# One more 16-token slice by gathered rows, and a pairwise layout for the dense activations and gates

**Profile.** How to read it: one execution, slowest core, us unless ns; L and a number is a source line. 1 busy time by engine, 2 the same in 40 slices (tenths; PEclk the granted TensorE clock), 3 DMA queues, 4 the chain that set the end, 5 groups by cost and what they waited for, 6 DMA issues and landing times.

```text
span 3021.0 us, 36556 instructions
## 1 busy us (share of the span) xinstructions
PE 2950.8 (98%) x13699; PEld 2426.1 (80%) x13699; DVE 2002.7 (66%) x3378; ACT 1077.5 (36%) x1652; POOL 914.1 (30%) x598
## 2 busy tenths in 40 slices
PE   8999999999999989999998999999999999999999
PEld 7877787887877765676767887888888889999999
DVE  6678535357788889954674288988422237888887
ACT  4266232223322332223453333339522233333332
POOL 0000000003403200000000049777887417656651
PEclk9999999999999999999999999999999999999999
DMA  6156436554354355533216535659966757999996
GB/s 220 52 182 232 137 106 213 182 198 161 126 175 176 124 191 201 165 117 105 96 38 207 183 119 143 137 142 176 192 140 143 242 176 261 352 367 375 340 370 216
DMA packets 331088, 564.98 MB, mean 187 GB/s; under 512 B 128664, under 2 KB 185112, under 8 KB 330528
## 3 DMA queue, kind: packets, MB, share of 16 engines
q1 hardware_dynamic: 202016, 476.96, 46.4%
q0 software_dynamic: 59392, 67.34, 8.6%
q10 hardware_dynamic: 69504, 18.35, 3.0%
HBM read 489.51 MB, written 140.12 MB: 208 GB/s over the span
## 4 chain that ended last, share of the span: by engine, by line
PE 84%; DVE 9%; POOL 2%; issue 2%; ACT 2%; DMA 0%; ACTq 0%; DVEq 0%; POOLq 0%
PE psum L684 84%; DVE psum L1918 1%; POOL wl L2351 1%; POOL gates_scratch L2371 1%; DVE wl L1542 1%; ACT wh L1122 1%; DVE trig L1637 0%; DVE yb L1754 0%; DVE trig L1640 0%; DVE trig L1642 0%; DVE trig L1639 0%; DVE trigw L1638 0%; DVE trigw L1641 0%; DVE lb L1745 0%; DVE st L1995 0%
## 5 line engine op out<-in xcount | busy, mean ns | idle before, releaser
L1542 DVE TENSOR_TENSOR wl<-ring,wh 128x1024 fp32r<-128x1024 f32 (+2 forms) x424 | 500.6, 1184 | 769.3 <-ACT wh L1122 768.0
L684 PE MATMUL psum<-h_hi,wh 128*128 128x512 f32 x2144 | 856.2, 399 | 32.1 <-DVE h_lo L1686 13.2
L684 PE MATMUL psum<-h_hi,wl 128*128 128x512 f32 x2144 | 849.7, 396 | 0.0
L684 PE MATMUL psum<-h_lo,wh 128*128 128x512 f32 x2144 | 849.6, 396 | 0.0
L1122 ACT ACTIVATE wh<-ring 128x1024 fp32r<-128x1024 f32 (+2 forms) x492 | 504.6, 1028 | 576.2 <-PE psum L684 556.4
L684 PEld LDWEIGHTS psum<-h_hi,wh 128*128 128x128 f32 x2144 | 406.0, 189 | 137.2 <-issue 38.8
L2351 POOL TENSOR_TENSOR wl<-ring,wh 128x1024 fp32r<-128x1024 f32 x68 | 176.0, 2592 | 1100.9 <-ACT wh L1122 1100.9
L684 PEld LDWEIGHTS psum<-h_hi,wl 128*128 128x128 f32 x2144 | 405.6, 189 | 96.0
L684 PEld LDWEIGHTS psum<-h_lo,wh 128*128 128x128 f32 x2144 | 405.9, 189 | 91.5 <-issue 1.7
L2371 POOL DMA_INDIRECT gates_scratch<-picks x256 | 421.8, 1648 | 107.7 <-issue 85.9
L684 PE MATMUL psum<-ews_lo,wh 128*128 128x384 f32 x1024 | 348.1, 340 | 0.0
(11 more groups left out here) (403 smaller groups left out, 3791.3 us busy)
## 6 DMA issues: line engine op xcount, KB each, us to landing
ring<-tables SPq DMA_DIRECT2D x256, 512.0 KB, 4.6
rows_scratch<-tables SPq DMA_DIRECT2D x128, 512.0 KB, 5.1
acts_scratch<-ga SPq DMA_DIRECT2D x128, 256.0 KB, 2.2
abuf<-acts_scratch SPq DMA_DIRECT2D x128, 192.0 KB, 5.8
gbuf<-gates_scratch SPq DMA_DIRECT2D x128, 192.0 KB, 7.1
ring<-w_up SPq DMA_DIRECT2D x44, 512.0 KB, 3.5
ring<-w_modb SPq DMA_DIRECT2D x32, 512.0 KB, 3.5
gates_scratch<-zeros SPq DMA_DIRECT2D x16, 1024.0 KB, 6.8
```

The costliest lines, as they stand in the source:

```text
L684: return nc.tensor.matmul(out, lhsT, rhs, start=first, stop=last, **kw)
L1542: TT(wl, slot(t, 0, size[t]), wh.bitcast(F32), ALU.subtract).then_inc(S("low_by_ve"), 1)
```

**Timings so far.**

| what | value |
|---|---|
| time, median of 3 runs | 3027.34 us (3025.29 to 3028.28) |
| the profiled execution: its own time, its span | 3023.04 us, 3021.0 us |
| granted TensorE clock, mean | 0.993 |
| PE busy / PE weight load / DVE / ACT / POOL | 98% / 80% / 66% / 36% / 30% of the span |
| chain that ended last | PE 84%, DVE 9%, POOL 2% of the span |

**Task.**

```
# 512 tokens, 8 heads, 128 x 128 = 16,384 experts, u_tab and v_tab: 16384 x 1024
scores = einsum('blhcd,hckd->blhck', q, sub_keys)
s_top, i_top = top_k(scores, 16)                   # 16 best keys of each half
cand_s = s_top[..., 0, :, None] + s_top[..., 1, None, :]
best_s, pos = top_k(cand_s, 16)                    # 16 best pairs: experts
gates = softmax(best_s)
act = gelu(einsum('td,thkd->thk', h_blk, u_tab[i_blk]))
out = einsum('thk,thkd->td', gates * act, v_tab[i_blk])
```

**Change tried.** Tokens 368 to 383 move from the dense product to the gathered one: TD becomes 368, and 16 more gathers hold eight packed picks for each of these tokens (128 partitions = 16 tokens x 8 groups). Their sums lie on 128 partitions for 16 tokens and are brought together at the end by 16 small matmuls with a selection matrix. The activations are stored by partition (P, PK, TD), with the last 144 tokens in a second array for the gathers, and SyncE loads activations and gates for two tiles in one transfer each. The scattering of gates on PE and DVE covers 112 tokens instead of 128.

```diff
+SX = 16
+NPICK = P + SX
+TD = T - NPICK
...
-TDS, TG = 2 * P, 32
+TDS, TG = 2 * P, 28
...
-        acts_d = nc.dram_tensor("acts_scratch", (PK, P, T), F32, kind="Internal").ap()
+        acts_d = nc.dram_tensor("acts_scratch", (P, PK, TD), F32, kind="Internal").ap()
+        picked_d = nc.dram_tensor("picked_scratch", (PK, P, NPICK), F32, kind="Internal").ap()
...
-            def gated(b):
-
+            def gated_two(p):
+
+                at, b = slice(2 * p % NV, 2 * p % NV + 2), 2 * p
                 if b >= NV:
-                    sp.wait_ge(S("ew_raw"), b - NV + 1)
-                sp.wait_ge(S(f"act_parked{b % 4}"), 16 * (b // 4 + 1))
-                sp.dma_start(abuf[:, b % NV, :], acts_d[b][:, 0:TD]).then_inc(S(f"gated{b % NV}"), 16)
-                sp.dma_start(gbuf[:, b % NV, :], gates_d[:, b, :]).then_inc(S(f"gated{b % NV}"), 16)
+                    sp.wait_ge(S("ew_raw"), b - NV + 2)
+                for k in (b, b + 1):
+                    sp.wait_ge(S(f"act_parked{k % 4}"), 32 * (k // 4 + 1))
+                sp.dma_start(abuf[:, at, :], acts_d[:, b:b + 2, :]).then_inc(S(f"gated{p % (NV // 2)}"), 16)
+                sp.dma_start(gbuf[:, at, :], gates_d[:, b:b + 2, :]).then_inc(S(f"gated{p % (NV // 2)}"), 16)
...
-                sp.dma_start(acts_d[j], ga4[:, j % 4, :]).then_inc(S(f"act_parked{j % 4}"), 16)
+                sp.dma_start(acts_d[:, j, :], ga4[:, j % 4, 0:TD]).then_inc(S(f"act_parked{j % 4}"), 16)
+                sp.dma_start(picked_d[j], ga4[:, j % 4, TD:T]).then_inc(S(f"act_parked{j % 4}"), 16)
+                if j == SPREAD_AT + 10:
+                    sp.wait_ge(S("picks_ready"), NB + 1)
+                    for q in range(P // SX):
+                        at = slice(q * SX, (q + 1) * SX)
+                        sp.dma_start(wanted[at, :, P:NPICK], t3(picks[:, NB - 2, :], P)[P - SX:P, :, at])\
+                            .then_inc(S("once_loaded"), 16)
...
-                if v + NV < PK:
-                    gated(v + NV)
+                if v % 2 and v + NV < PK:
+                    gated_two((v + NV) // 2)
...
-                            pe.wait_ge(S("rows_summed"), PK + 1)
+                            pe.wait_ge(S("rows_summed"), NPICK + 1)
                         dc = 4 * half + c
-                        last = nc.tensor.transpose(psum[:, dc, TD:T], accs[:, 0, dc * P:(dc + 1) * P], ident[:, :])
+                        at = slice(dc * P, (dc + 1) * P)
+                        for q in range(2):
+                            mm(psum[:, dc, TD:TD + SX], accs[2 + q][:, at], sel, q == 0, q == 1)
+                        last = nc.tensor.transpose(psum[:, dc, TD + SX:T], accs[0][:, at], ident[:, :])
...
-                acc, by = accs[:, k % 2, :], share_of[:, k:k + 1]
-                if k < 2:
+                acc, by = accs[k % 2 + 2 * (k >= P)], share_of[:, k:k + 1]
+                if k % P < 2:
...
-                while added < PK and (added + 1) * (PK - LAG - 2) <= (k + 1 - LAG) * PK:
+                while added < NPICK and (added + 1) * (PK - LAG - 2) <= (k + 1 - LAG) * NPICK:
                     add_row(added)
                     added += 1
...
-            for k in range(NV_ROWS, PK):
-                if k % PICK_GROUP == 0 and k // PICK_GROUP + 1 < PK // PICK_GROUP:
+            for k in range(NV_ROWS, NPICK):
+                if k % PICK_GROUP == 0 and k // PICK_GROUP + 1 < NPICK // PICK_GROUP:
                     pick_acts(k // PICK_GROUP + 1)
                 pick_row(k)
```

More of the change, by code:

```diff
@@ L43 @@
 NV = 6
-TD = T - P
+SX = 16
+NPICK = P + SX
+TD = T - NPICK
 NV_ROWS = 10
 COPY_FROM = 40
-ONCE = {"vecs": 16, "bsrow": 32, "x": 48, "cum": 64, "keys": 96}
+ONCE = {"vecs": 16, "bsrow": 32, "x": 48, "cum": 64, "keys": 96, "packed": 96 + 16 * (P // SX)}
 PICK_GROUP = 16
@@ L415, in build @@
         ews, er = both("ews", B + 2 * NV * TD, NV, TD), ar("er", B + 4 * NV * TD, 2, TD)
-        accs, act_s, share_of = ar("accs", B + 10240, 2, D), *(ar(n, B + 12288 + k * P, 1, P)[:, 0, :] for k, n in
-                                                               enumerate(("act_s", "share_of")))
+        accs = [ar(f"accs{k}", at, 1, D)[:, 0, :] for k, at in enumerate((B + 10240, B + 11264, 4096, 5120))]
+        act_s, share_of = (ar(n, B + 12288 + k * NPICK, 1, NPICK)[:, 0, :] for k, n in enumerate(("act_s", "share_of")))
         vrow = [ar(f"vrow{k}", B + at, 1, D)[:, 0, :] for k, at in
                 enumerate([16400 + D * k for k in range(7)] + [13312 + D * k for k in range(3)])]
-        row_of, act_of = (ar(n, B + 26640 + k * P, 1, P, U32)[:, 0, :] for k, n in enumerate(("row_of", "act_of")))
-        gate_s = ar("gate_s", B + 26896, 1, P)[:, 0, :]
+        wanted = ar("wanted", B + 26640, 3, NPICK)
+        row_of, act_of, gate_s = wanted[:, 0, :].bitcast(U32), wanted[:, 1, :].bitcast(U32), wanted[:, 2, :]
+        sel = ar("sel", B + 26640 + 3 * NPICK, 1, SX)[:, 0, :]
         silu = ar("silu", B + 26000, KD, 2 * MA)
@@ L665, in _ @@
                         sp.wait_ge(S(f"gates_parked{tb}"), 16 * ((TD - TDS) // TG // 2))
-                    for b in range(NV):
-                        gated(b)
+                    for p in range(NV // 2):
+                        gated_two(p)
             for v in range(PK):
@@ L1505, in _ @@
                 if j >= 4:
-                    act.wait_ge(S(f"act_parked{j % 4}"), 16 * (j // 4))
+                    act.wait_ge(S(f"act_parked{j % 4}"), 32 * (j // 4))
                 A(ga4[:, j % 4, :], psum[:, 4 + j % 2, :], ACT.Gelu_apprx_tanh).then_inc(S("ea_ready"), 1)
@@ L2201, in block_picks @@
                 link(v.reciprocal(grec, gsum))
-                to = gate_s if tb == NB - 1 else picks[:, tb, 2 * P:3 * P]
+                to = gate_s[:, 0:P] if tb == NB - 1 else picks[:, tb, 2 * P:3 * P]
                 link(TT(t3(to, TOPK), t3(bexp, TOPK), grec.unsqueeze(2).to_broadcast([P, PH, TOPK]), ALU.mult))
@@ L2212, in block_picks @@
                     link(STT(fa, second, float(P), first, ALU.mult, ALU.add))
-                    link(v.tensor_copy(row_of, fa))
-                    link(TS(fb, fa, float(T), token[:, tb:tb + 1], ALU.mult, ALU.add))
-                    v.tensor_copy(act_of, fb).then_inc(S("picks_ready"), 1)
+                    link(v.tensor_copy(row_of[:, 0:P], fa))
+                    link(TS(fb, fa, float(NPICK), token[:, tb:tb + 1], ALU.mult, ALU.add))
+                    TS(act_of[:, 0:P], fb, float(TD), None, ALU.subtract).then_inc(S("picks_ready"), 1)
             ve.wait_ge(S("one_col_ready"), 3)
@@ L2249, in _ @@
             ve.wait_ge(S("picksT_ready"), 1)
+            first, second = picks[:, NB - 2, 0:P], picks[:, NB - 2, P:2 * P]
+            link(STT(fa, second, float(P), first, ALU.mult, ALU.add))
+            link(TS(fb, fa, float(NPICK), token[:, NB - 2:NB - 1], ALU.mult, ALU.add))
+            link(TS(fb, fb, float(TD), 0.0, ALU.subtract, ALU.max))
+            link(v.tensor_copy(first.bitcast(U32), fa))
+            link(v.tensor_reduce(sel, ident[:, :].rearrange("p (q t) -> p t q", t=SX), AX, ALU.add))
+            v.tensor_copy(second.bitcast(U32), fb).then_inc(S("picks_ready"), 1)
             link(v.tensor_copy(picks_hi[:, 0:P], picksT[:, 2, 0:P]))
@@ L2260, in gated @@
             def gated(b):
-                ve.wait_ge(S(f"gated{b % NV}"), 32 * (b // NV + 1))
+                ve.wait_ge(S(f"gated{b // 2 % (NV // 2)}"), 32 * (b // NV + 1))
                 wait(ve, S("ew_ready"), b - 1)
@@ L2303, in _ @@
                     rest_of_gated(k + 4)
-                while added < PK and (added + 1) * (PK - LAG - 2) <= (k + 1 - LAG) * PK:
+                while added < NPICK and (added + 1) * (PK - LAG - 2) <= (k + 1 - LAG) * NPICK:
                     add_row(added)
                     added += 1
-            assert added == PK
-            ve.wait_ge(S("rows_summed"), PK)
-            TT(accs[:, 0, :], accs[:, 0, :], accs[:, 1, :], ALU.add).then_inc(S("rows_summed"), 1)
+            assert added == NPICK
+            ve.wait_ge(S("rows_summed"), NPICK)
+            TT(accs[0], accs[0], accs[1], ALU.add).then_inc(S("rows_summed"), 1)
             for dc in range(KD):
@@ L2399, in pick_acts @@
                     g.indirect_dma_start(out=act_s[:, k:k + 1], out_offset=None,
-                                         in_=acts_d.rearrange("j p t -> (j p t)").unsqueeze(1),
+                                         in_=picked_d.rearrange("j p t -> (j p t)").unsqueeze(1),
                                          in_offset=bass.IndirectOffsetOnAxis(ap=act_of[:, k:k + 1], axis=0))\
                         .then_inc(S(f"acts_picked{n % 2}"), 16)
-            gp.wait_ge(S("picks_ready"), NB)
+            gp.wait_ge(S("picks_ready"), NB + 1)
+            gp.wait_ge(S("once_loaded"), ONCE["packed"])
             gp.wait_ge(S("rows_copied"), 16 * PK)
@@ L2412, in _ @@
             for k in range(4):
-                gp.wait_ge(S(f"act_parked{k}"), 16 * (PK // 4))
```

(5 more changed lines are left out.)

**Forecast.** TensorE was taken to set the pace; 21.6 and 1.9 us saved, less up to 3.7 us and a microsecond or two, made about 18 us. With a few microseconds left for waits, it predicted 3011 us, between 3003 and 3027.

**Effect.** Change in run time: +2.5%.

The changed kernel takes 3104.52 us (median of 8 runs, 3090.95 to 3108.94) against 3026.28 us for the kernel before (median of 8); the ratio is 1.0253 (95% interval 1.0236 to 1.027), so it is 78 us slower. The profiled execution has a span of 3098.6 us (its own time 3100.37 us).

A forecast was written before the change was run, and what follows sets the result against it.

The forecast's parts named there:

- the dense product is bound by TensorE: In the last 540 us TensorE has no idle time; DVE, busy 82 of 100 us, waits for ACT, which waits for TensorE.
- a matmul of 368 columns starts every 168 ns: Dense product: 0.44 ns a column, from 175 ns at 384 columns and 231 at 512; 3072 matmuls save 21.6 us.
- 3.7 us for the selecting matmuls: At the end, 16 added selecting matmuls on TensorE cost at most 231 ns each, 3.7 us.
- a microsecond or two: At the end, TensorE may wait this much longer for the last rows.
- The whole sum, 18 us: All TensorE savings and additions together were forecast to make the kernel about 18 us faster.
- scattering four groups fewer saves 1.9 us: Scattering of gates: four groups of tokens fewer save 16 matmuls of 256 columns, about 1.9 us.
- GpSimd's extra gathers lie beside the path: GpSimd gets 32 more gathers, taken to fit since it waits for DVE 114 us in 400.
- waits for rows after each burst: Waits after each burst of 16 small gathers were called likely; a few microseconds of the sum were left for such losses.
- DVE has room for 16 more additions: DVE gets 16 additions of 1.28 us, 20.5 us, against 66 us of idle time in 400.
- the DMA queues for 8 MB more of rows: DMA queues, the tightest with packets filling 94% of engine time, get 8 MB more rows and a 4% shorter step.
- the larger packets which paid for the rows: Loads of activations and gates send half as many packets of nearly twice the size, expected to pay for added rows.
- The strongest way to the other side: Pairs load one step later, about 11 us ahead; needing 11 us, four tiles take 18 us, not 16: about 3065 us.

**Why the prediction was wrong.**

The measured outcome, 78 us slower, has two causes. One is the store of the gates from staging to DRAM: with 112 scattered tokens in four pieces instead of 128, each row of a store became 112 bytes, with one end or both off a multiple of 64 bytes, a store landed after 40.9 us instead of 19.5, and the dense product began 51.8 us later. With pieces of 32, 32, 32 and 16 tokens, nothing else altered, it began at 2475.5 us as in the kernel before (2475.2), and the time fell from 3104.52 to 3046.81 us. The other is the burst of 16 small gathers on GpSimd, which fetch the activations of a later group of rows and hold back the next rows: with them spread, one before each row, the dense product took 524.4 us instead of 567.2 (541.9 in the kernel before). The first cost 52 us in the profiled execution and 39 to 41 us in three other runs with the same stores, the second about 40. With both altered the kernel took 3005.78 us, 19.8 us under the kernel before on that chip (3025.57).

The Trainium skill ("DMA: Bandwidth & Descriptors", Specifications) says that under 512 bytes a transfer misses line rate because the engine reads, modifies and writes. That puts 128 and 112 bytes on the same side; here the place of the row decided: 15.9 ns a packet for 128-byte rows on a multiple of 128 bytes, 57.9 ns for rows of the same length that lie 16 bytes past a multiple of 64.

Point by point:

- That the dense product is bound by TensorE, and that a matmul of 368 columns starts every 168 ns, by a straight line through 384 and 512 columns, was right once nothing else stood in the way: with both causes removed, 596 matmuls in 100 us, 167.8 ns. The product took 524.4 us with the gathers spread and 527.4 us with both removed, against 541.9, 14.5 to 17.5 us less, where 21.6 us less 3.7 us for the selecting matmuls and a microsecond or two were forecast. The whole sum, 18 us, was near the 19.8 us that the kernel with both causes removed gained in its median; in the profiled executions it gained 14.1 us.
- That scattering four groups fewer saves 1.9 us is the step that failed most. It counted the matmuls that go and put the store that carries their result at nothing: the piece went from 32 to 28 tokens, and that cost 39 to 52 us. The line was in the diff, but the store's row length and landing time were in no term of the sum; in the kernel before, the store was hidden behind two staging buffers. Even the 1.9 us did not show: with both causes removed the product began at 2475.1 us, against 2475.2.
- That GpSimd's extra gathers lie beside the path, because it waited for DVE 114 us in 400, failed as well. An average of idle time hid its order: 16 gathers in a row, about 25 us before (1.24 us each with 0.3 us between), and then some 10 us until the next rows are issued and have landed (an estimate, from a median of 8.6 us to landing), fit in the 38 us that ten fetched rows last at 3.9 us a row. With 144 rows DVE takes one every 3.3 us, so that ten last 33 us, and the burst takes some 29 us (1.54 us each; why longer is not shown) and again some 10 us pass until rows land (median 8.9 us): DVE waited 57.5 us in seven pieces, about 8 us each. The prediction named waits for rows after each burst, and gave them a few microseconds; they were worth about 40.
- That DVE has room for 16 more additions, and the DMA queues for 8 MB more of rows, held: with both causes removed DVE was busy 88 to 90 of 100 us, the queues moved 383 GB/s from 2600 to 2960 us, against 357 before, and TensorE had no gap from 2480 to 2980 us. That it was the larger packets which paid for the rows is not shown: no run had both causes removed and loads of one tile.
- The strongest way to the other side was said to be the latency of the pair loads, at 3065 us. The direction came about, not the mechanism: the kernel was slower, but two-tile loads landed in 7.5 us, sooner than single ones before (9.2), and with single loads put back alone the product still took 558.6 us (3077.43 us in all). The waits for gates mostly followed the waits for rows: spreading the gathers brought them from 41.3 to 15.6 us with the pairs kept.

**What to carry to other kernels.**

When a tile size changes, follow it to every store that carries its pieces: the byte length and place of each row in DRAM can matter more than the work saved, and a double-buffered store that is hidden today has a limit. Idle time of an engine in a long average says little where its work comes in bursts; set the length of the burst beside the time that the buffers ahead of it last. Then alter the order alone before blaming bandwidth or latency.

**What the runs showed of the hardware.**

- Rows of 64 to 128 bytes written from SBUF to DRAM cost 15.9 to 18.8 ns of a DMA engine's time a packet where both ends lie on a multiple of 64 bytes, 32.2 ns for the 112-byte rows, of which one end lies off a multiple of 32, and 57.9 ns for rows of 128 bytes moved by 16, of which both ends do (one run). It is not the start alone: the first store of 112-byte rows starts each on a multiple of 64 and landed after 40.5 us, the second and third after 40.9 us. The landing time of these stores also varied between runs of the same kernel, 36.2 and 40.9 us. Why an end off such a multiple costs (a read of the target, or something else) was not tried.
- A store that is still under way can hold the engine that issues the next. In the changed kernel ACT issued the fourth store 16.7 us after the third, the issue took 16.3 us, and TensorE waited for ACT's next activation 6.1 us. With pieces of 32, 32, 32 and 16 tokens it issued the fourth 10.2 us after the third, and the issue took 10.3 us although the third landed in 23.4 us; TensorE did not wait. In the kernel before, where the fourth came 23.2 us after the third, which landed in under 20 us, it took 0.5 us.
- The issue of a small gather on GpSimd takes from 0.94 to 2.96 us. Between 2731.8 and 2744.5 us, where DVE ran almost without pause, four of the 16 of a burst took 2.93 us or more, and the two behind them, with DVE idle, 0.95 and 0.94 us. The mean of the small ones from 2600 to 3000 us was 1.54 us in the changed kernel against 1.24 before. The Trainium skill ("GPSIMD Engine Reference", Specifications) says that GpSimd shares its SBUF interfaces with VectorE; the trace fits that, but no run here isolates it.
- After 18.6 us without work TensorE came back at the lower of its two levels, 1.2 GHz (the mean granted clock was 0.60 from 2096 to 2119 us, and 1.00 in the 56 us before): matmuls of 512 columns start 0.43 us apart from 2119.0 us on, and 0.23 us at the higher level later (start, length):

```profile
2114.73 1.22 PE L697 MATMUL psum<-hbg,hots 128*128 128x256 f32 x4 [18.61 <-DVE stage L2260]
...
2119.00 0.63 PE L697 MATMUL psum<-h_hi,wh 128*128 128x512 f32 x1
2119.43 0.63 PE L697 MATMUL psum<-h_lo,wh 128*128 128x512 f32 x1
...
2121.57 0.39 PE L697 MATMUL psum<-h_lo,wh 128*128 128x512 f32 x1
2121.80 0.40 PE L697 MATMUL psum<-h_hi,wl 128*128 128x512 f32 x1
```
